# Norm arithmetic moved to GpSimd, PSUM banks split in two sets, and the state update placed before the retention output

## The chip, the cores and the metric

The kernel runs on the 8 cores of one Trainium2 chip. Each core runs the same program on its own 4,096 tokens, and no core waits for another. The metric is the device time in microseconds of the slowest core. Engines are named as in the profile: PE is TensorE, PEld its weight loads, DVE is VectorE, ACT is ScalarE, POOL is GpSimd, SP is SyncE.

## The reference

One decoder layer over `x` (4, 8192, 1024), float32. Cut to what matters:

```python
h = rmsnorm(x, pre_mix_norm)                        # x * rsqrt(mean(x^2) + EPS) * gain
q_r, k_r, v_r, g_r, q_s, k_s, v_s, gate_r, gate_s = split(h @ w_in)
# retention, 4 heads, chunks of 128 tokens; per head a state S (128 x 256)
o = (q k^T * decay) v + (q * dec) S                 # inner and cross part
S = chunk_decay * S + (k * dec)^T v                 # then carried to the next chunk
ret = silu(g_r) * (o - mean(o)) * rsqrt(var(o) + EPS)      # group norm per head
# sliding window of 128, 8 query heads on 2 kv heads, ALiBi, a sink logit per head
swa = (exp(s - penalty) @ v_s) / (sum(exp) + exp(sink))
m = sigmoid(gate_r) * (ret @ w_ret_out) + sigmoid(gate_s) * (swa @ w_swa_out)
x = x + rmsnorm(m @ w_out, post_mix_norm)
u = relu(rmsnorm(x, pre_mlp_norm) @ w_up) ** 2
x = x + rmsnorm(u @ w_down, post_mlp_norm)
```

## The kernel before, in words

A small recorder (`MK.add`) takes operations in the order in which the Python code calls it. Every engine then executes its own operations strictly in that order, and an operation waits on a semaphore for the last writer of what it reads, and for the readers of what it overwrites. So the order of the calls is the order of each engine's queue; there is no scheduler. A matmul waits for its bank to be free in the same way, and a PSUM bank is one object: a reader waits for the last matmul into the bank, whichever half it reads.

A core's work has four parts, each in chunks of 128 tokens:

- **Prefix** (32 chunks): the 4,096 tokens before the core's own. They only build the retention state S: norm, transpose, keys and values, `kv`.
- **Stage A** (32 full chunks): the whole input projection, retention and window attention. Results go to DRAM.
- **Stage B** (8 groups of 4 chunks): output projections of the two mixers, the gates, `w_out`, post norm, residual.
- **Stage C** (16 groups of 2 chunks): the MLP. `c_up` runs 16 of 32 feature tiles, then `c_prep` norms the next group, then `c_up` runs the other 16, then `c_down`.

Between the stages stands a barrier. The weights are loaded by DMAs issued from the POOL queue (`load_w`, L353, and L494/L500), with at most 12 in flight, so that queue waits for loads to land before it issues more; other POOL operations written after them come after them. The loads of inputs and all stores are issued on SP.

The order of calls of one iteration `ci` of stage A is (L789 to L811): `flush_stores`, `load(ci+3)`, `norm(ci+2)`, `scores(ci)`, `proj(ci+1)`, `tr(ci+2)`, `o_gn(ci)`, `kv(ci)`, `swaout(ci)`, `ret_tr(ci-1)`. The names that the text uses:

- `norm` (`rms_front`, L356): Square on ACT with the sum of squares, Sqrt on ACT (L361), reciprocal on DVE (L364), the scaling into `xs` on DVE (L365). `post_norm_residual` (L387) does the same after `w_out` and `w_down`, with Sqrt at L399, and adds the residual on POOL (L418).
- `scores`: one bank of retention scores, whose reader is DVE (`PT`, L653), and four banks of window scores (L663), each read by an Exp on ACT (`es`, L670). POOL multiplies `es` with the penalty into `pT` (L677); `es` has two buffers.
- `proj`: nine banks, from the q projection (L557, three groups of 32 matmuls of 128 columns) to the gates (L548, 512 columns).
- `o_gn`: two banks of retention output; on DVE the statistics (L702, L704), then Sqrt on ACT (L706), reciprocal and bias on DVE (L708, L709), the normalised `on` on ACT (L714), `ret` on DVE (L718).
- `kv`: two banks, DVE updates `S` (L633) four times, ACT casts it (L638).
- `swaout`: two banks, `bot` (numerator) and `bden` (denominator). DVE adds the sink (`dn`, L742), takes the reciprocal (L745) and multiplies with `bot` (`swaT`, L746).
- `ret_tr`: transposes `ret` through one bank; DVE copies it out (L385).

Banks are handed out in turn by `next_bank()` from all eight. An iteration of stage A takes 22, so any bank that a step writes is the one that was taken eight steps ago.

Of the kernel before, what the change touches and what calls it, by code (L numbers as in the profile page):

```python
# [281 lines left out]
def build(NT=32, NP=32, phases="PABC", dbg=False):  # L282
    nc = bass.Bass("TRN2", target_bir_lowering=False)
    mk = MK(nc)
    sb = SBAlloc(nc)
    _, cd = _consts(True)
# [46 lines left out]
    bank_ctr = [0]  # L333

    def next_bank():
        b = banks[bank_ctr[0] % 8]
        bank_ctr[0] += 1
        return b
# [48 lines left out]
    def post_norm_residual(bk0, bk1, xres, gam, xo, tag):  # L387
        ss = small(tag + "ss")
# [10 lines left out]
        mk.add("act", lambda e: e.activation(out=rs.t[:, 0:1], in_=ss.t[:, 2:3], func=AF.Sqrt, scale=1.0 / D,  # L399
                                             bias=epst.t[:, 0:1]),  # L400
               reads=[ss.b, epst.b], writes=[rs.b])
        mk.add("dve", lambda e: e.reciprocal(out=rs.t[:, 1:2], in_=rs.t[:, 0:1]), reads=[rs.b], writes=[rs.b])
# [31 lines left out]
    junk_t = sb.alloc([128, 1024], BF16, "junk")  # L434
    if "A" in phases or "P" in phases:
# [32 lines left out]
        dn2_r = [sb.alloc([128, 512], F32, "dn2") for _ in range(2)]  # L468
        swaT_r = [sb.alloc([128, 512], BF16, "swaT") for _ in range(2)]
# [213 lines left out]
        def o_gn(c):  # L683
# [3 lines left out]
            bo = [next_bank(), next_bank()]  # L687
# [12 lines left out]
            for h in range(4):  # L700
# [21 lines left out]
        def swaout(c, rp):  # L722
# [52 lines left out]
        n = len(seq)  # L775
        if n:
# [12 lines left out]
            for ci in seq:  # L789
# [27 lines left out]

    if "B" in phases:
# [298 lines left out]
```

How the kernel before makes its waits and increments, by code:

```python
        def run_engine(e, h):  # L148
            waited = {}
            def wait(sem, val):
                key = id(sem)
                if waited.get(key, 0) >= val:
                    return
                h.wait_ge(sem, val)
                waited[key] = val
            for op in self.ops[e]:
                for d in op.deps_c.values():
                    wait(prog[d.eng], d.seq)
                for d in op.deps_d:
                    wait(d.dsem, d.dval)
                if op.dma:
                    if op.dprev:
                        wait(op.dsem, op.dprev)
                    ins = op.fn(h)
                    ins.then_inc(op.dsem, 16)
                else:
                    ins = op.fn(h)
                    if op.needs_inc:
                        ins.then_inc(prog[e], 1)
            if e == "sp":
                lastval = {}
                for op in final_dma:
                    k = id(op.dsem)
                    if k not in lastval or lastval[k][1] < op.dval:
                        lastval[k] = (op.dsem, op.dval)
                for sem, val in lastval.values():
                    wait(sem, val)
```

## Time and profile before

| | |
|---|---|
| Median of 2 runs | 3298.48 us (3294.42 to 3302.55) |
| The profiled execution's own time | 3289.93 us |
| Its span, slowest core | 3288.4 us (cores 3279.5 to 3288.4) |
| Mean granted TensorE clock | 0.859 to 0.862 of full speed on the eight cores |
| PE busy | 2405.2 us, 73% of the span |
| DVE, ACT, POOL busy | 911.5, 1046.2 and 812.4 us |
| Prefix, about 0 to 290 us | of it some 93 us until all weights are in |
| Stage A to about 1400 us | 34.2 us for each full chunk |
| Stage B to about 2114 us | |
| Stage C to 3288 us | 68.4 us for each group of two chunks |

A row of the timeline gives the start in us from the span's start, the length, the engine, the line of the kernel, the operation with output and inputs, how many rows of that kind were merged (x32), and in brackets how long the engine had been idle before and what released it. Full clock of PE is written 1.00, and 0.50 is the lower level.

### The profile page before, as it was taken

To read this page: it belongs to the slowest core of one execution; us is meant where nothing else is said; L and a number is where in the kernel's file an instruction comes from. 1 tells how busy PE (TensorE), PEld (TensorE's weight loads), DVE (VectorE), ACT (ScalarE), POOL (GpSimd) and SP (SyncE) were. 2 spreads that over 40 slices of the span, in tenths; PEclk is the share of its full clock that TensorE was granted. 3 is DMA by queue.
4 is the path that set the end of the run, shared out by engine and by line. 5 is a ranking of instruction groups with operands and counts; after the bars stand their busy time and mean duration, and the time that the engine had idled before them with its cause. 6 is when DMAs were issued, how large, how long until landed. Compare 5 with 4: busy or idle time off the path is not lost.

```text
span 3288.4 us, 48001 instructions; the slowest of 8 cores (3279.5 to 3288.4 us)
## 1 busy us (share of the span) xinstructions
PE 2405.2 (73%) x16144; PEld 1446.0 (44%) x16144; DVE 911.5 (28%) x1610; ACT 1046.2 (32%) x1973; POOL 812.4 (25%) x922
## 2 busy tenths in 40 slices
PE   2788767666675666509888789447888788887888
PEld 1345444344443444304333334134555565565655
DVE  1565454444544445402222222100010100101000
ACT  1344444444444444302222222122223232233322
POOL 4000111121211212121222223332234332343333
PEclk8999878778787887759899989778999899998999
DMA  9221011010100101092233322492111111111111
GB/s 173 74 71 46 27 39 35 30 44 30 44 30 30 44 30 38 19 159 63 84 85 86 91 84 90 115 176 57 39 52 65 39 39 39 52 65 39 39 39 46
DMA packets 159807, 201.06 MB, mean 61 GB/s; under 512 B 99536, under 2 KB 106704, under 8 KB 159440
## 3 DMA queue, kind: packets, MB, share of 16 engines
q1 hardware_dynamic: 131120, 163.90, 16.1%
q0 software_dynamic: 28448, 34.09, 7.1%
q8 instruction: 135, 2.21, 0.3%
q14 instruction: 104, 0.85, 0.1%
HBM read 177.51 MB, written 54.53 MB: 71 GB/s over the span
## 4 chain that ended last, share of the span: by engine, by line
PE 54%; DMA 16%; DVE 11%; issue 8%; ACT 5%; POOL 5%; SPq 1%; DVEq 0%; another core or an unknown queue 0%; POOLq 0%; ACTq 0%
PE bank L548 14%; PE bank L1037 13%; PE bank L1013 9%; PE bank L557 7%; DMA xTg<-xT_s 3%; DVE dn L745 3%; POOL uT L1020 3%; PE bank L910 3%; DMA retTg<-retT_s 3%; PE bank L918 2%; ACT on L714 2%; PE bank L896 2%; DMA swaTg<-swaT_s 2%; DMA winA<-w_in 2%; DMA wup<-w_up 2%
## 5 line engine op out<-in xcount | busy, mean ns | idle before, releaser
L1013 PE MATMUL bank<-cxT,wup 128*128 128x256 bf16 x4096 | 478.8, 281 | 27.7 <-ACT rr L1018 20.5
L548 PE MATMUL bank<-winA,xT 128*128 128x512 bf16 (+1 forms) x2312 | 471.3, 363 | 37.3 <-ACT xT L383 24.7
L677 POOL TENSOR_TENSOR pT<-es,c_e 128x512 bf16<-128x512 f32 x128 | 187.0, 1490 | 1105.8 <-ACT es L670 1105.8
L1037 PE MATMUL bank<-wdn,uT 128*128 128x512 bf16 x2048 | 449.0, 381 | 12.4 <-DMA wdn<-w_down 12.4
L1013 PEld LDWEIGHTS bank<-cxT,wup 128*128 128x128 bf16 x4096 | 413.7, 101 | 91.1 <-issue 28.7
L1020 POOL TENSOR_TENSOR uT<-rr 128x256 bf16<-128x256 f32 x512 | 308.2, 612 | 260.2 <-ACT rr L1018 242.6
L557 PE MATMUL bank<-xT,winA 128*128 128x128 bf16 x3336 | 243.1, 247 | 135.9 <-DVE swaT L746 126.1
L548 PEld LDWEIGHTS bank<-winA,xT 128*128 128x128 bf16 x2312 | 212.3, 98 | 275.2 <-issue 50.8
L1037 PEld LDWEIGHTS bank<-wdn,uT 128*128 128x128 bf16 x2048 | 201.3, 98 | 254.1 <-issue 18.7
L557 PEld LDWEIGHTS bank<-xT,winA 128*128 128x128 bf16 x3336 | 237.8, 113 | 151.8 <-issue 151.8
L1018 ACT ACTIVATE rr<-bank 128x256 f32<-128x256 f32 x512 | 196.2, 384 | 301.5 <-POOL uT L1020 159.4
L896 PE MATMUL bank<-retTg,wro 128*128 128x512 bf16 x512 | 131.6, 404 | 154.5 <-DMA swaTg<-swaT_s 90.3
L663 PE MATMUL bank<-qsT,ksT 64*128 64x512 bf16 x128 | 72.3, 572 | 225.0 <-ACT on L714 158.7
L397 DVE TENSOR_TENSOR dss<-dss 128x1 f32<-128x1 f32 x32 | 5.1, 159 | 706.4 <-ACT junk L394 706.4
L418 POOL TENSOR_TENSOR cxo<-cxo,cxres 128x1024 f32<-128x1024 f32 x32 | 75.0, 2344 | 460.3 <-DVE cxo L406 460.3
L376 PE MATMUL bank<-ident,cxs 128*128 128x128 bf16 x256 | 32.4, 306 | 191.6 <-DVE cxs L365 149.5
L896 PEld LDWEIGHTS bank<-retTg,wro 128*128 128x128 bf16 x512 | 51.9, 102 | 222.9 <-issue 169.2
L928 POOL TENSOR_TENSOR mT<-t,t 128x512 bf16<-128x512 f32 x64 | 80.7, 1266 | 248.9 <-DVE t L926 224.1
L910 PE MATMUL bank<-xTg,wg 128*128 128x512 bf16 x512 | 128.8, 397 | 16.5 <-DVE xo L403 15.4
L418 POOL TENSOR_TENSOR xo<-xo,xres 128x1024 f32<-128x1024 f32 x32 | 75.0, 2343 | 260.1 <-DMA xres<-x 211.6
L663 PEld LDWEIGHTS bank<-qsT,ksT 64*128 64x128 bf16 x128 | 12.7, 101 | 273.7 <-issue 273.5
L924 DVE TENSOR_TENSOR t<-bank,sgr 128x512 f32<-128x512 f32 x64 | 44.2, 691 | 298.1 <-ACT sgr L922 160.9
(102 smaller groups left out, 2709.9 us busy)
## 6 DMA issues: line engine op xcount, KB each, us to landing
xin<-xprev SPq DMA_DIRECT2D x32, 512.0 KB, 3.5
xin<-x SPq DMA_DIRECT2D x32, 512.0 KB, 4.0
xres<-x SPq DMA_DIRECT2D x32, 512.0 KB, 4.1
out<-xo SPq DMA_DIRECT2D x32, 512.0 KB, 2.9
cxin<-out SPq DMA_DIRECT2D x32, 512.0 KB, 5.4
cxres<-out SPq DMA_DIRECT2D x32, 512.0 KB, 5.5
out<-cxo SPq DMA_DIRECT2D x32, 512.0 KB, 3.0
xT_s<-xT SPq DMA_DIRECT2D x32, 256.0 KB, 2.2
```

The source lines that it names most:

```text
L418: mk.add("pool", lambda e: e.tensor_tensor(out=xo.t[:], in0=xo.t[:], in1=xres.t[:], op=ALU.add), reads=[xo.b, xres.b], writes=[xo.b])
L548: ins = e.matmul(bk.t[:, boff:boff + ncols], lhsT=xT.t[:, k, :], rhs=winA.t[:, k, c0:c0 + ncols], start=(k == 0), stop=(k == 7))
L557: ins = e.matmul(bk.t[:, boff:boff + 128], lhsT=winA.t[:, k, c0:c0 + 128], rhs=xT.t[:, k, :], start=(k == 0), stop=(k == 7))
L663: mk.add("pe", (lambda g, kk, bs: lambda e: e.matmul(bs.t[:], lhsT=kk.t[g * 64:(g + 1) * 64, :], rhs=qsT.t[g * 64:(g + 1) * 64, :, :].rear ...
L677: mk.add("pool", (lambda pT, es, ec: lambda e: e.tensor_tensor(out=pT.t[:], in0=es.t[:], in1=ec, op=ALU.mult))(pT, es, ec), reads=[es.b, e ...
L745: mk.add("dve", lambda e: e.reciprocal(out=dn2.t[:], in_=dn.t[:]), reads=[dn.b], writes=[dn2.b])
L896: ins = e.matmul(bYR.t[:], lhsT=wro.t[:, k, dsl], rhs=retTg.t[:, k, :], start=(k == 0), stop=(k == 7))
L910: ins = e.matmul(bGR.t[:], lhsT=wg.t[:, k, dsl], rhs=xTg.t[:, k, :], start=(k == 0), stop=(k == 7))
L1013: ins = e.matmul(bk.t[:, 0:GT], lhsT=wup.t[:, k, ft * 128:(ft + 1) * 128], rhs=xTg.t[:, k, :], start=(k == 0), stop=(k == 7))
L1018: mk.add("act", (lambda rr, bk: lambda e: e.activation(out=rr.t[:], in_=bk.t[:, 0:GT], func=AF.Relu))(rr, bk), reads=[bk.b], writes=[rr.b])
L1020: mk.add("pool", (lambda rr, ft: lambda e: e.tensor_tensor(out=uT.t[:, ft, :], in0=rr.t[:], in1=rr.t[:], op=ALU.mult))(rr, ft), reads=[rr. ...
L1037: ins = e.matmul(bz[ct].t[:], lhsT=uT.t[:, ff, cc * 128:(cc + 1) * 128], rhs=wdn.t[:, ff, ct * 512:(ct + 1) * 512], start=(ff == 0), stop= ...
```

## The change

The Sqrt on ACT and the reciprocal on DVE of all norms become two operations on POOL: a multiply-add of the mean with EPS, and a power of -0.5. The final multiply of the window attention moves from DVE to POOL; since POOL cannot read PSUM, ACT first copies `bot` into SBUF (`botS`). In the prefix and stage A, `next_bank()` hands out only banks 0 to 3; `o_gn` always takes banks 4 and 5, `swaout` banks 6 and 7. `kv(ci)` is called before `o_gn(ci)`. Stages B and C keep all eight banks in turn.

```diff
-        b = banks[bank_ctr[0] % 8]
+        p = bank_pool[0]
+        b = banks[p[bank_ctr[0] % len(p)]]
...
@@ rms_front (post_norm_residual has the same, reading ss.t[:, 2:3])
-        mk.add("act", lambda e: e.activation(out=rs.t[:, 0:1], in_=ss.t[:, 0:1], func=AF.Sqrt, scale=1.0 / D,
-                                             bias=epst.t[:, 0:1]),
-               reads=[ss.b, epst.b], writes=[rs.b])
-        mk.add("dve", lambda e: e.reciprocal(out=rs.t[:, 1:2], in_=rs.t[:, 0:1]), reads=[rs.b], writes=[rs.b])
+        mk.add("pool", lambda e: e.tensor_scalar(out=rs.t[:, 0:1], in0=ss.t[:, 0:1], scalar1=1.0 / D, scalar2=EPS,
+                                                 op0=ALU.mult, op1=ALU.add),
+               reads=[ss.b], writes=[rs.b])
+        mk.add("pool", lambda e: e.tensor_tensor(out=rs.t[:, 1:2], in0=rs.t[:, 0:1], in1=mhalf.t[:, 0:1], op=ALU.pow),
+               reads=[rs.b, mhalf.b], writes=[rs.b])
...
+    mk.add("pool", lambda e: e.memset(mhalf.t[:], -0.5), writes=[mhalf.b])
...
@@ o_gn
-            bo = [next_bank(), next_bank()]
+            bo = [banks[4], banks[5]]
...
-            mk.add("act", lambda e: e.activation(out=rsd.t[:], in_=mv.t[:, :, 1], func=AF.Sqrt, bias=epst.t[:, 0:1]),
-                   reads=[mv.b, epst.b], writes=[rsd.b])
-            mk.add("dve", lambda e: e.reciprocal(out=rsd.t[:], in_=rsd.t[:]), reads=[rsd.b], writes=[rsd.b])
+            mk.add("pool", lambda e: e.tensor_scalar(out=nb.t[:], in0=mv.t[:, :, 1], scalar1=EPS, scalar2=None, op0=ALU.add),
+                   reads=[mv.b], writes=[nb.b])
+            mk.add("pool", lambda e: e.tensor_tensor(out=rsd.t[:], in0=nb.t[:], in1=mhalf.t[:], op=ALU.pow),
+                   reads=[nb.b, mhalf.b], writes=[rsd.b])
...
@@ swaout
-            bot = next_bank()
-            bden = next_bank()
+            bot = banks[6]
+            bden = banks[7]
...
+            mk.add("act", lambda e: e.copy(out=botS.t[:], in_=bot.t[:]), reads=[bot.b], writes=[botS.b])
             mk.add("dve", lambda e: e.reciprocal(out=dn2.t[:], in_=dn.t[:]), reads=[dn.b], writes=[dn2.b])
-            mk.add("dve", lambda e: e.tensor_tensor(out=swaT.t[:], in0=bot.t[:], in1=dn2.t[:], op=ALU.mult),
-                   reads=[bot.b, dn2.b], writes=[swaT.b])
+            mk.add("pool", lambda e: e.tensor_tensor(out=swaT.t[:], in0=botS.t[:], in1=dn2.t[:], op=ALU.mult),
+                   reads=[botS.b, dn2.b], writes=[swaT.b])
...
+        bank_pool[0] = [0, 1, 2, 3]
...
@@ the loop of stage A
+                    kv(ci, Sbf[(ci + 1) % 2])
                     o_gn(ci)
-                    kv(ci, Sbf[(ci + 1) % 2])
...
+    bank_pool[0] = list(range(8))
     if "B" in phases:
```

How this moves the instructions, at the three places on which the prediction rests. The line numbers of the changed kernel are a few higher (L656 is the old L649, L670 the old L663, L564 the old L557, L660 the old L653, L368 the old L365, L684 the old L677, L640 the old L633, L755 the old L745).

PE before, from the retention scores of a chunk to the first group of the next projection; names of tiles carry a buffer's number, and the brackets name the engines whose semaphores the instruction waits for:

```order
L649 MATMUL bank7<-qrT_25_68,krT_29_72 128x128 x3
L663 MATMUL bank0<-qsT_31_74,ksT_34_77 128x512 [waits prog_dve,prog_act]
L663 MATMUL bank1<-qsT_31_74,ksT_35_78 128x512 [waits prog_dve,prog_act]
L663 MATMUL bank2<-qsT_31_74,ksT_34_77 128x512 [waits prog_dve]
L663 MATMUL bank3<-qsT_31_74,ksT_35_78 128x512 [waits prog_dve]
L557 MATMUL bank4<-xT_22_65,winA_3_46 128x128 [waits prog_dve]
```

The same place of the changed kernel:

```order
L656 MATMUL bank1<-qrT_27_70,krT_31_74 128x128 x3
L670 MATMUL bank2<-qsT_33_76,ksT_34_77 128x512 [waits prog_act]
L670 MATMUL bank3<-qsT_33_76,ksT_35_78 128x512 [waits prog_dve]
L670 MATMUL bank0<-qsT_33_76,ksT_34_77 128x512 [waits prog_dve]
L670 MATMUL bank1<-qsT_33_76,ksT_35_78 128x512 [waits prog_dve]
L564 MATMUL bank2<-xT_25_68,winA_4_47 128x128 [waits prog_act]
```

The retention scores and the fourth window score of the same chunk now share a bank (bank 1 here). The projection's first matmul used to wait for the reader of `bot` in the previous chunk (bank 4); it now waits for an Exp on ACT.

DVE in the changed kernel, from the state update of one chunk to the retention scores of the next (the rows of the first three statistics repeat and are left out):

```order
L640 SCALAR_TENSOR_TENSOR S_57<-S_57,bank 128x256 x4
...
L711 BN_AGGR gnmv_114<-gnst_112 128x2
L717 SCALAR_TENSOR_TENSOR gnnb_118<-gnmv_114,gnrs_116 128x4
L726 TENSOR_TENSOR ret_94<-on_92,sg_88 128x1024
L750 TENSOR_TENSOR dn_104<-bank,sinkc_55 128x512
L755 RECIPROCAL dn_63_106<-dn_104 128x512
L388 COPY retT_95<-bank 128x1024
L368 SCALAR_TENSOR_TENSOR xs_64<-xin_60,frs_123,gpre_48 128x1024
L660 TENSOR_TENSOR PT_89<-bank,c_dt_49 128x512
```

`S` used to come after `ret` (L718), and `swaT` stood between the reciprocal and `retT`. `xs` stands ahead of `PT`, as before, but its factor now comes from POOL.

POOL in the changed kernel, one chunk of stage A; before, the queue held only the four `pT`:

```order
L713 TENSOR_SCALAR gnnb_75_118<-gnmv_71_114 128x4
L715 TENSOR_TENSOR gnrs_73_116<-gnnb_75_118,mhalf_3_46 128x4
L756 TENSOR_TENSOR swaT_67_110<-botS_65_108,dn2_63_106 128x512
L363 TENSOR_SCALAR frs_80_123<-fss_76_119 128x1
L366 TENSOR_TENSOR frs_80_123<-frs_80_123,mhalf_3_46 128x1
L684 TENSOR_TENSOR pT_56_99<-es_54_97,c_e_9_52 128x512
L684 TENSOR_TENSOR pT_57_100<-es_55_98,c_e_9_52 128x512
```

The norm of the chunk after next stands behind `swaT` of this one.

## Rows read from the trace of the kernel before

**Rows 1.** Windows: stretch, length, each engine's busy us (count), clock, DMA.
```profile
100.00:200.00 100.00, 87.53 (x507) 43.82 (x507) 61.42 (x116) 42.66 (x72) 0.00 (x0) 1.00 0.25 74
...
309.00:1400.00 1091.00, 715.59 (x6173) 468.65 (x6170) 515.43 (x894) 472.81 (x698) 187.05 (x128) 0.80 0.10 34
```

**Rows 2.** Timeline, one full chunk: start us, us, engine, line, operation, idle before.
```profile
507.01 0.27 PE L692 MATMUL bank<-v,PT 128*128 128x256 bf16 x1
...
507.71 0.43 DVE L702 BATCH_NORM_STATS2 gnst<-bank 128x6 f32<-128x256 f32 x1 [3.58 <-PE bank L694]
...
510.71 0.18 DVE L704 BATCH_NORM_AGGREGATE gnmv<-gnst 128x2 f32<-128x6 f32 x1
...
510.97 1.28 ACT L706 ACT_TABLE_LOAD   x1 [2.41 <-DVE gnmv L704]
...
512.95 0.16 DVE L709 SCALAR_TENSOR_TENSOR gnnb<-gnmv,gnrs 128x4 f32<-128x4 f32 x1
...
515.85 1.23 DVE L718 TENSOR_TENSOR ret<-on,sg 128x1024 bf16<-128x1024 f32 x1 [2.74 <-ACT on L714]
...
518.10 0.95 DVE L633 SCALAR_TENSOR_TENSOR S<-S,bank 128x256 f32<-128x256 f32 x2 [0.17 <-DVE S L633]
...
519.75 3.35 DVE L745 RECIPROCAL dn<-dn 128x512 f32<-128x512 f32 x1
...
520.09 1.05 ACT L359 ACTIVATE xs<-xin 128x1024 bf16<-128x1024 f32 x1
...
522.93 1.09 ACT L670 ACTIVATE es<-bank 128x512 f32<-128x512 f32 x2
...
523.28 0.69 DVE L746 TENSOR_TENSOR swaT<-bank,dn 128x512 bf16<-128x512 f32 x1 [0.17 <-DVE dn L745]
...
524.12 7.71 PE L557 MATMUL bank<-xT,winA 128*128 128x128 bf16 x104 [4.34 <-DVE swaT L746]
...
524.82 1.32 DVE L365 SCALAR_TENSOR_TENSOR xs<-xin,frs,gpre 128x1024 bf16<-128x1024 f32 x1 [0.18 <-DVE frs L364]
...
526.07 0.68 DVE L653 TENSOR_TENSOR PT<-bank,c_dt 128x512 bf16<-128x512 f32 x1
```

**Rows 3.** Small and 512-column GpSimd operations: timeline, then the page's groups.
```profile
1.05 0.10 POOL L433 MEMSET eps<- 128x1 f32 x1 [0.35 <-POOLq L283]
...
L677 POOL TENSOR_TENSOR pT<-es,c_e 128x512 bf16<-128x512 f32 x128 | 187.0, 1490 | 1105.8 <-ACT es L670 1105.8
...
L928 POOL TENSOR_TENSOR mT<-t,t 128x512 bf16<-128x512 f32 x64 | 80.7, 1266 | 248.9 <-DVE t L926 224.1
```

**Rows 4.** Timeline at the start: the last memset, the fourth prefix projection.
```profile
86.57 1.12 POOL L505 MEMSET Sbf<- 128x1024 bf16 x1
...
93.41 5.78 PE L548 MATMUL bank<-winA,xT 128*128 128x512 bf16 x24 [0.40 <-ACT xT L383]
```

**Rows 5.** Stage B: timeline of one group, then the waits (total, times, longest).
```profile
1739.31 0.75 DVE L403 SCALAR_TENSOR_TENSOR xo<-bank,brs,gpm 128x512 f32<-128x512 f32 x1 [19.09 <-DMA out<-xo]
...
1740.80 2.34 POOL L418 TENSOR_TENSOR xo<-xo,xres 128x1024 f32<-128x1024 f32 x1 [4.67 <-DMA xres<-x]
...
PE bank L896 <- DVE xo L403: 64.3, 6, 12.2
```

**Rows 6.** Timeline of one group of stage C: both norms.
```profile
2395.59 0.16 DVE L397 TENSOR_TENSOR dss<-dss 128x1 f32<-128x1 f32 x1 [11.15 <-ACT junk L394]
...
2396.64 0.75 DVE L403 SCALAR_TENSOR_TENSOR cxo<-bank,drs,gpml 128x512 f32<-128x512 f32 x1 [0.24 <-DVE drs L402]
...
2411.08 0.19 ACT L359 ACTIVATION_READ_ACCUMULATOR cxs<-cxin 128x1 f32 x1
...
2412.09 1.28 DVE L365 SCALAR_TENSOR_TENSOR cxs<-cxin,crs,gpl 128x1024 bf16<-128x1024 f32 x1 [0.17 <-DVE crs L364]
```

**Rows 7.** Timeline at the start of stage C.
```profile
2179.02 6.12 POOL L1020 TENSOR_TENSOR uT<-rr 128x256 bf16<-128x256 f32 x10
...
2232.61 7.72 PE L1037 MATMUL bank<-wdn,uT 128*128 128x512 bf16 x23 [7.99 <-DMA wdn<-w_down]
```

More of the change, by code:

```diff
@@ L333, in build @@
     bank_ctr = [0]
+    bank_pool = [list(range(8))]
     def next_bank():
-        b = banks[bank_ctr[0] % 8]
+        p = bank_pool[0]
+        b = banks[p[bank_ctr[0] % len(p)]]
         bank_ctr[0] += 1
@@ L398, in post_norm_residual @@
                reads=[ss.b], writes=[ss.b])
[L399 to L402, printed above, removed]
+        mk.add("pool", lambda e: e.tensor_scalar(out=rs.t[:, 0:1], in0=ss.t[:, 2:3], scalar1=1.0 / D, scalar2=EPS,
+                                                 op0=ALU.mult, op1=ALU.add),
+               reads=[ss.b], writes=[rs.b])
+        mk.add("pool", lambda e: e.tensor_tensor(out=rs.t[:, 1:2], in0=rs.t[:, 0:1], in1=mhalf.t[:, 0:1], op=ALU.pow),
+               reads=[rs.b, mhalf.b], writes=[rs.b])
         mk.add("dve", lambda e: e.scalar_tensor_tensor(out=xo.t[:, 0:512], in0=bk0.t[:], scalar=rs.t[:, 1:2],
@@ L434, in build @@
     junk_t = sb.alloc([128, 1024], BF16, "junk")
+    mhalf = sb.alloc([128, 4], F32, "mhalf")
+    mk.add("pool", lambda e: e.memset(mhalf.t[:], -0.5), writes=[mhalf.b])
     if "A" in phases or "P" in phases:
@@ L468, in build @@
         dn2_r = [sb.alloc([128, 512], F32, "dn2") for _ in range(2)]
+        botS_r = [sb.alloc([128, 512], F32, "botS") for _ in range(2)]
         swaT_r = [sb.alloc([128, 512], BF16, "swaT") for _ in range(2)]
@@ L744, in swaout @@
             dn2 = dn2_r[c % 2]
+            botS = botS_r[c % 2]
+            mk.add("act", lambda e: e.copy(out=botS.t[:], in_=bot.t[:]), reads=[bot.b], writes=[botS.b])
             mk.add("dve", lambda e: e.reciprocal(out=dn2.t[:], in_=dn.t[:]), reads=[dn.b], writes=[dn2.b])
-            mk.add("dve", lambda e: e.tensor_tensor(out=swaT.t[:], in0=bot.t[:], in1=dn2.t[:], op=ALU.mult),
-                   reads=[bot.b, dn2.b], writes=[swaT.b])
+            mk.add("pool", lambda e: e.tensor_tensor(out=swaT.t[:], in0=botS.t[:], in1=dn2.t[:], op=ALU.mult),
+                   reads=[botS.b, dn2.b], writes=[swaT.b])
             pending_stores.append((lambda e: e.dma_start(out=swaT_d[c], in_=swaT.t[:]), [swaT.b],
```

## The prediction, made before the change was run

> **What bounds the kernel now.** I looked first at busy time by stage. In the prefix PE is busy 88% of the time at full clock, and 36 matmuls a chunk make 507 rows in 100 us some 7.1 us a chunk; in stage A it is busy 66% at a clock of 0.80 [rows 1]. So the prefix is near PE's limit and stage A is not: 1,091 us for 32 chunks are 34.1 us each. The timeline of one full chunk shows why [rows 2]. After the retention matmuls (507.01, called T below) one chain runs on DVE and ACT: statistics, a table load of 1.28 us for Sqrt, bias, normalising, `ret`, the four updates of `S`, the sink, a reciprocal of 3.35 us, `swaT`. PE has only four small matmuls meanwhile, and starts the next projection at 524.12, T + 17.1, when `swaT` frees the bank of `bot`. From there to the next T it works without a stop (17 us). A change in stage A is therefore worth what it does to the 17.1 us.
>
> **Stage A, step by step.** With four banks in turn, every step needs the bank taken four steps ago. The fourth window score needs the bank of the retention scores, so it waits for their reader, `PT` on DVE; PE's queue is in order, and the projection stands behind it. In DVE's queue `PT` stands behind `xs`, and `xs` waits for POOL's power, which stands behind `swaT` on POOL, which waits for the reciprocal. The projection no longer waits for `bot` by its bank; it waits for the same reciprocal by way of POOL and `PT`. Let P be the time of a pair on POOL (multiply-add, wait for itself, power), and take 0.2 us for each hand-over to or from POOL (an estimate: DVE to ACT takes 0.1, 510.89 to 510.97 [rows 2], and I double it). After T, now the first matmul of `kv`:
>
> - `S` starts at +0.5 (the statistics start at +0.7 after four matmuls, here two are waited for) and takes 2.1 (two pairs of 0.95 and 0.17 between): +2.6.
> - The statistics take 3.2 (507.71 to 510.89): +5.8.
> - Hand-over, P, hand-over: +6.2 + P. Before, the table load, Sqrt and reciprocal took 2.1 here (510.89 to 512.95).
> - Bias to the end of `ret`: 4.1 (512.95 to 517.08): +10.3 + P.
> - Sink and reciprocal: 4.05 (519.05 to 523.10): +14.35 + P. This is earlier than before (+16.1) if P is under 1.7.
> - Hand-over and `swaT` on POOL. The same shape takes 1.27 and 1.49 us there [rows 3]; 1.35: +15.9 + P. It was 0.69 on DVE.
> - The norm's pair: +15.9 + 2P. Hand-over, `xs` 1.32, `PT` 0.6 (it ended at 526.75, 0.6 after `xs`): +18.0 + 2P.
> - The fourth window score and the way to the projection: 0.5. The projection starts at **+18.5 + 2P**, against +17.1.
>
> The copy `botS` lies on ACT beside the reciprocal and costs nothing; the third window score waits for `retT` (about +15.2 + P) and is no limit. Exp 3 and 4 have to wait for `pT` on POOL (two `es` buffers), now behind the norm's pair, and end near +19.7 + 2P. Their banks are wanted by the third and fourth group of the projection, 4.7 us and more after its start (7.71 us for 104 matmuls [rows 2], groups of 32), so the projection covers this. From there to the next T nothing is added.
>
> **The price of P.** The trace has no power and no small arithmetic on POOL. Below stands MEMSET of one column, 0.10 us; above, a multiply of 256 columns, 0.61 (6.12 for ten) [rows 3, 7]. With 0.17 for an operation that waits for its own engine (the gap between the two pairs of `S` [rows 2]) a pair takes 0.37 to 1.39. I take the middle, 0.9, since a power is more work than a multiply, but on 1 or 4 columns. A gain is excluded: something is issued. Nothing in the trace excludes a power that is far dearer than 0.61, which is a rival below. The Trainium skill (GPSIMD Engine Reference, section 3.1) counts POOL's arithmetic at about 2.6 cycles per element and a dispatch in tens of cycles, which would put a pair near 0.3 us; no run here shows it, and the sum would be that of the cheap case below.
> So a chunk gets longer by 1.4 + 1.8 = 3.2 us. 31 projections are started in this way: **+99 us**. By the bounds +66 to +130.
> The chunk's removed table load is in this sum at the 1.28 us of its row. The Trainium skill (ScalarE: Activation LUTs, What ACT_TABLE_LOAD costs) gives about 2.7 us. By that price the change would save 1.4 us more a chunk, 44 in all; the row decides.
>
> **The start.** The weights' loads are issued on POOL, which is free only after the last memset, at 87.69 [rows 4]. Before, norms did not need POOL: three projections were done by then, and the fourth started at 93.41. Now the first norm stands behind the loads in POOL's queue: pair and hand-over 1.1, `xs` 1.3, transpose, copy and hand-overs 2.5 bring the first projection to about 92.6. The fourth then follows three prefix chunks of 7.1 later, 113.9, plus 1.5 for the low clock after idling: +22. Three input loads of 0.5 MB no longer compete with the weights, which may bring POOL's end forward by up to 7: **+18** (range 14 to 23). In the rest of the prefix the pair lies beside a projection; I take 0.
>
> **Stage B.** `post_norm_residual` now has its pair on POOL, behind the residual add of the chunk before, and that add waits for its load. Before, the scaling of the third chunk (1739.31) waited only for an old store, and PE waited for the bank it frees, as in six groups [rows 5]. Now it comes after the second chunk's add (1740.80 to 1743.14) + P + 0.2 = 1744.2, 4.9 later; the fourth chunk is late by the same. The loads keep their pace, so this is once a group. Seven groups with merging behind: 7 × (4.0 + P) = **+35** (31 to 38). Removed table loads are not on this path.
>
> **Stage C.** Three norm chains a group hold up PE. After `w_down`, the sum ends at 2395.75 and the scaling starts at 2396.64, 0.89; in `c_prep` 2411.27 to 2412.09, 0.82, twice [rows 6]. Now each is 0.4 + P = 1.3: 3P - 1.33 = +1.4 a group, 15 groups: **+20** (-3 to +43). At its start POOL is free of loads at 2179.02 [rows 7]. Before, `c_up` had filled its banks by then; now the first norm starts there, and `c_down` is reached some 18 us later. But before, its last quarter waited for weights until 2232.61 [rows 7]; most of the delay runs into that wait: **+4** (3 to 7).
>
> **Sum.** 99 + 18 + 35 + 20 + 4 = +176. The profiled execution took 3289.9, so 3466; the median of the runs is 8.6 higher. I say **3468 us**, 5% slower.
>
> **Rivals.**
> - **Cheap pair** (P at 0.37): 66 + 18 + 31 - 3 + 3 = +115, 3405 us. For it: few columns. Against it: a power is no memset. 0.15.
> - **Dear pair** (P about 2.5): 198 + 20 + 46 + 93 + 7 = +364, 3654 us. For it: POOL's ordinary multiply is already twice as slow as DVE's, 1.27 against 0.69, and a power is a function in software. Against it: so few elements. 0.17. Already at P = 2.1 the time is 3610.
> - **Not slower**: the projection gets free of the attention's tail. If `PT` were not what holds the fourth window score (were it issued before `xs`, or its bank another), PE would start the projection once the first Exp is out: bias at 6.2 + P, normalising 2.9, `botS` 0.6, Square to the first Exp 3.1 (520.09 to 523.5, less Sqrt) [rows 2]: +12.8 + P, or 13.7. That gives 31 × -3.4 = -105 in stage A and -28 in all, 3262 us; with the cheap pair 31 × -3.9, about 3218, over 2% faster. It decides from the point where `PT` is done before +13. Against it stand the bank numbers and DVE's order as listed ahead. 0.09 within 2%, 0.04 faster.
> The forecast itself gets 0.55.
>
> **Range and chances.** The forecast's own bounds are 3405 to 3530 (P from 0.37 to 1.39). Below, the cheap case needs a little room: 3385. Above, I go to P = 2.1, about 3600, and leave out the dearer half of that rival and the cases that are not slower. 2% is 66 us, about what a measurement of this kernel tells from no change. Faster by over 2%: 0.04; within: 0.09; slower: 0.87.
>
> **What the profile after would show.** Right: in stage A the projection's first matmuls start about 0.5 us after `PT` ends, PE's longest waits there end with `PT` and `retT`, and a chunk takes 37.4 us; POOL's order is `swaT`, pair, `pT` without gaps; the first transpose comes after 87 us or somewhat earlier; stage B's waits for the scaling grow by about 5 us; stage C's group takes 69.8. The Sqrt table loads are gone. Wrong: a pair over 1.4 us, projections that start before `PT`, a prefix pitch above 7.1 (the pair would have left its cover), or a transpose before 80 us.

## The result, and the profile after

The changed kernel takes **3526.6 us** (median of 11 runs) against 3294.3 (median of 10 beside it). The ratio is **1.0685, 95% interval 1.0673 to 1.0698**: slower by 6.9%. It lies inside the range given, 59 us above the predicted time. In some runs of every kernel the cores of one die (0 to 3, or 4 to 7) show a lower granted clock and take some per cent longer; medians count all runs, ratios leave these out, and where no ratio is given, fastest runs are compared. The profiled execution's span is 3524.5 us against 3288.4.

The stages stand at these places in the two traces (us from the span's start; "projection" is the first matmul of one):

| stretch | before | after | longer by | by the medians of the 8 cores | predicted |
|---|---|---|---|---|---|
| start, to the fourth prefix projection | 93.41 | 111.96 | 18.6 | 17.6 | 18 |
| rest of the prefix, to the first full projection | 292.07 | 314.44 | 3.8 | 2.7 | 0 |
| stage A, to the last full projection (31 chunks) | 1343.91 | 1512.28 | 146.0 | 144.6 | 99 |
| to the load of B's gamma | 1400.14 | 1568.97 | 0.5 | 0 | 0 |
| stage B, to the load of C's gamma | 2114.24 | 2331.28 | 48.2 | 38.3 | 35 |
| stage C, to the end | 3288.4 | 3524.5 | 19.1 | 24.1 | 24 |

The first columns compare the slowest core of each trace, core 5 before and core 3 after. Stages B and C differ from core to core: stage B takes 710.4 to 717.9 us before and 747.1 to 762.3 after, core 3 being the longest of the eight, and stage C is longest before on core 5. So the medians of the eight cores say more of these two stages, and by them both came out within 4 us of what was predicted.

The losses stand where they were predicted, but for some 3 us in the rest of the prefix, and stage A carries nearly all of what was missed. The same two windows as in [rows 1], of the kernel after (stretch, length, busy us and count of each engine, clock, DMA):

```profile
100.00:200.00 100.00, 86.37 (x502) 43.28 (x501) 58.08 (x98) 37.05 (x56) 10.08 (x28) 1.00 0.24 74
309.00:1400.00 1091.00, 625.84 (x5539) 422.17 (x5538) 443.10 (x703) 380.99 (x563) 252.46 (x252) 0.77 0.10 30
```

In stage A PE does 5,539 matmuls where it did 6,173, at a clock of 0.77 for 0.80. Only POOL's busy time rises. One full chunk of the timeline, to be laid beside [rows 2]; its T, the first matmul of `kv`, is 600.66:

```profile
600.66 0.60 PE L634 MATMUL bank<-v,kdec 128*128 128x256 bf16 x4
...
606.12 0.18 DVE L711 BATCH_NORM_AGGREGATE gnmv<-gnst 128x2 f32<-128x6 f32 x1
606.46 0.23 POOL L713 TENSOR_SCALAR gnnb<-gnmv 128x4 f32<-128x4 f32 x1 [20.49 <-DVE gnmv L711]
606.84 1.03 POOL L715 TENSOR_TENSOR gnrs<-gnnb,mhalf 128x4 f32<-128x4 f32 x1
607.98 0.16 DVE L717 SCALAR_TENSOR_TENSOR gnnb<-gnmv,gnrs 128x4 f32<-128x4 f32 x1 [1.68 <-POOL gnrs L715]
...
613.14 3.35 DVE L755 RECIPROCAL dn<-dn 128x512 f32<-128x512 f32 x1
...
616.41 0.63 DVE L388 COPY retT<-bank 128x1024 bf16<-128x1024 bf16 x1
616.70 1.26 POOL L756 TENSOR_TENSOR swaT<-botS,dn 128x512 bf16<-128x512 f32 x1 [8.83 <-DVE dn L755]
617.18 0.58 PE L670 MATMUL bank<-qsT,ksT 64*128 64x512 bf16 x1 [12.75 <-DVE retT L388]
618.05 0.19 POOL L363 TENSOR_SCALAR frs<-fss 128x1 f32<-128x1 f32 x1
618.38 0.54 POOL L366 TENSOR_TENSOR frs<-frs,mhalf 128x1 f32<-128x1 f32 x1
618.90 5.90 POOL L684 TENSOR_TENSOR pT<-es,c_e 128x512 bf16<-128x512 f32 x4
619.18 2.06 DVE L368 SCALAR_TENSOR_TENSOR xs<-xin,frs,gpre 128x1024 bf16<-128x1024 f32 x1 [2.14 <-POOL frs L366]
...
621.16 0.68 DVE L660 TENSOR_TENSOR PT<-bank,c_dt 128x512 bf16<-128x512 f32 x1
621.99 0.58 PE L670 MATMUL bank<-qsT,ksT 64*128 64x512 bf16 x1 [4.22 <-DVE PT L660]
622.50 2.74 PE L564 MATMUL bank<-xT,winA 128*128 128x128 bf16 x24
```

Read from below: the projection at 622.50 stands behind the fourth window score, which waited 4.22 us for `PT`; `PT` stands behind `xs`, `xs` behind POOL's power, the power behind `swaT`, `swaT` behind the reciprocal. That is the predicted chain, link by link. It ends at T + 21.8; before, the projection started at T + 17.1, and 20.3 was predicted. (This chunk is a little late: over the sixth to the twenty-fourth projection the mean is T + 21.6.) Four rows of PE's waits, summed (total us, times, longest), of the kernel after:

```profile
PE bank L670 <- DVE retT L388: 375.0, 30, 12.8
PE bank L670 <- DVE PT L660: 141.5, 30, 18.0
PE bank L922 <- DVE xo L407: 102.8, 13, 13.8
PE bank L908 <- DVE xo L407: 7.3, 6, 2.3
```

The first two were named ahead of the run. The last two are stage B's. They answer to the row of [rows 5] and to a second one of the kernel before:

```profile
PE bank L910 <- DVE xo L403: 15.4, 7, 3.3
```

So stage B had two such waits a group before, about 80 us in 13 waits; now it has 110 in 19.

### The profile page after: what moved, and what is told of

It reads as the page before. It is cut to its first block, busy times and chain, and to the rows that moved or that the text cites. A ratio compares the mean times of both kernels' runs of the same rounds, so it can differ in the third digit from the quotient of the medians.

```text
span 3524.5 us, 47639 instructions; the slowest of 8 cores (3499.7 to 3524.5 us)
## 1 busy us (share of the span) xinstructions
PE 2402.9 (68%) x16144; PEld 1454.0 (41%) x16144; DVE 876.8 (25%) x1386; ACT 948.8 (27%) x1764; POOL 1011.4 (29%) x1339
## 4 chain that ended last, share of the span: by engine, by line
PE 56%; DMA 12%; DVE 9%; issue 9%; POOL 8%; ACT 3%; SPq 1%; DVEq 0%; POOLq 0%; ACTq 0%
PE bank L555 13%; PE bank L1049 13%; PE bank L1025 11%; PE bank L564 7%; DMA xTg<-xT_s 3%; DMA xres<-x 3%; DVE dn L755 3%; PE bank L922 3%; DMA retTg<-retT_s 2%; PE bank L930 2%; ACT on L722 2%; PE bank L908 2%; DMA swaTg<-swaT_s 2%; PE bank L379 2%; POOL uT L1032 2%
## 5 line engine op out<-in xcount | busy, mean ns | idle before, releaser
L670 PE MATMUL bank<-qsT,ksT 64*128 64x512 bf16 x128 | 55.7, 478 | 517.5 <-DVE retT L388 375.0
L564 PE MATMUL bank<-xT,winA 128*128 128x128 bf16 x3336 | 251.2, 252 | 6.1 <-ACT xs L361 3.7
L564 PEld LDWEIGHTS bank<-xT,winA 128*128 128x128 bf16 x3336 | 245.5, 117 | 20.4 <-issue 20.4
L670 PEld LDWEIGHTS bank<-qsT,ksT 64*128 64x128 bf16 x128 | 10.0, 97 | 550.4 <-issue 547.1
L922 PE MATMUL bank<-xTg,wg 128*128 128x512 bf16 x512 | 143.4, 430 | 103.1 <-DVE xo L407 102.8
L713 POOL TENSOR_SCALAR gnnb<-gnmv 128x4 f32<-128x4 f32 x32 | 7.3, 228 | 642.1 <-DVE gnmv L711 642.1
L684 POOL TENSOR_TENSOR pT<-es,c_e 128x512 bf16<-128x512 f32 x128 | 186.6, 1487 | 1.0 <-ACT es L677 1.0
L368 DVE SCALAR_TENSOR_TENSOR xs<-xin,frs,gpre 128x1024 bf16<-128x1024 f32 x64 | 103.9, 1624 | 165.4 <-POOL frs L366 107.7
L640 DVE SCALAR_TENSOR_TENSOR S<-S,bank 128x256 f32<-128x256 f32 x256 | 107.6, 420 | 132.1 <-PE bank L634 107.7
L934 ACT ACTIVATE sgr<-bank 128x512 f32<-128x512 f32 x64 | 38.2, 597 | 369.6 <-PE bank L922 369.6
```

The lines of the kernel that those rows point to most:

```text
L564: ins = e.matmul(bk.t[:, boff:boff + 128], lhsT=winA.t[:, k, c0:c0 + 128], rhs=xT.t[:, k, :], start=(k == 0), stop=(k == 7))
L640: mk.add("dve", (lambda h, bk: lambda e: e.scalar_tensor_tensor(out=S.t[:, h * 256:(h + 1) * 256], in0=S.t[:, h * 256:(h + 1) * 256], scal ...
L684: mk.add("pool", (lambda pT, es, ec: lambda e: e.tensor_tensor(out=pT.t[:], in0=es.t[:], in1=ec, op=ALU.mult))(pT, es, ec), reads=[es.b, e ...
L922: ins = e.matmul(bGR.t[:], lhsT=wg.t[:, k, dsl], rhs=xTg.t[:, k, :], start=(k == 0), stop=(k == 7))
```

## The experiments

All times below belong to runs beside the kernel before, which took 3294 to 3296 us at its fastest. Beside `e5`, `e8`, `e9` and `e10` it took 3340 at its fastest, so for these four no ratio is given. The pitch of a chunk is taken in stage A between the sixth and the twenty-fifth full projection; before it is 34.16 us, after 38.84.

### e1_banks8: the change with all eight banks in turn

```diff
-            bo = [banks[4], banks[5]]
+            bo = [next_bank(), next_bank()]
-            bot = banks[6]
-            bden = banks[7]
+            bot = next_bank()
+            bden = next_bank()
-        bank_pool[0] = [0, 1, 2, 3]
```

> The changed kernel with only the bank split undone: all eight banks in turn, in stage A too; norms on POOL, botS and the new order stay. Theory (the bank shared by the retention scores and the fourth window score holds PE): the projection then waits only for botS, about T + 11.6 instead of T + 21.8 (T: first matmul of the state update), a chunk takes 28.7 to 30 us instead of 38.8, and the whole 3200 to 3260 us, faster than both kernels. Rival (the added POOL steps themselves are the cost, the banks do little): a chunk stays near 38 us and the whole above 3450.

Measured: 3326.7 us, ratio 1.0046 (1.0008 to 1.0083), pitch 32.43. The split of the banks is where most of the loss comes from: 6.4 us a chunk go with it. But it is not the whole gain expected (28.7 to 30 us a chunk). The projection now starts at T + 10.9 (11.6 expected) and stops inside for the same `PT`, by 2.7 us at the median, for its bank is the one that the retention scores had eight steps ago (timeline of `e1_banks8`):

```profile
605.88 5.94 POOL L684 TENSOR_TENSOR pT<-es,c_e 128x512 bf16<-128x512 f32 x4
606.18 2.06 DVE L368 SCALAR_TENSOR_TENSOR xs<-xin,frs,gpre 128x1024 bf16<-128x1024 f32 x1 [2.16 <-POOL frs L366]
608.16 0.68 DVE L660 TENSOR_TENSOR PT<-bank,c_dt 128x512 bf16<-128x512 f32 x1
608.99 0.61 PE L564 MATMUL bank<-xT,winA 128*128 128x128 bf16 x8 [2.10 <-DVE PT L660]
```

### e5_split_alone: the kernel before with the split of the banks alone

The edit is `e1_banks8` the other way round, made on the kernel before: four banks in turn, 4 and 5 for `o_gn`, 6 and 7 for `swaout`.

> The kernel before with the bank split alone: banks 0 to 3 in turn in prefix and stage A, banks 4 to 7 fixed for the retention and attention outputs; norms, swaT and order as before. Theory (the fourth window score shares its bank with the retention scores and waits for PT, which stands last on DVE): PT ends near T + 19.8, the projection starts near T + 20.3 instead of T + 17.1, 37.3 us a chunk, about 3395 us. So the split alone would cost some 100 us. Rival (the split only frees the projection, the POOL steps cost): a chunk at or under 34 us, 3290 or less.

Measured: pitch 37.55 us (37.3 expected), fastest run 3411.4. The split alone costs 3.4 us a chunk, 105 in 31, with all norms as they were and nothing moved to POOL.

### e3_scores_first: the change with the scores issued ahead of the norm

```diff
-                if ci + 2 <= last:
-                    norm(ci + 2)
                 if ci >= 0:
                     scores(ci, R[ci - 1])
+                if ci + 2 <= last:
+                    norm(ci + 2)
```

> The changed kernel with one swap: scores(ci) is called before norm(ci+2), so PT stands ahead of xs on DVE and pT ahead of the norm's pair on POOL; banks stay split. Theory (PT behind xs behind POOL is the gate): the fourth window score comes right after retT, the projection at about T + 17.7 instead of T + 21.8, some 34.7 us a chunk and 3395 us. Rival (the reader of the retention scores is not what PE waits for): within 20 us of 3525.

Measured: 3402.6 us (fastest), pitch 34.49, as the theory had it. The wait for `PT` is gone; `PT` now follows `retT` at once (timeline of `e3_scores_first`):

```profile
588.74 0.63 DVE L388 COPY retT<-bank 128x1024 bf16<-128x1024 bf16 x1
...
589.29 0.67 DVE L660 TENSOR_TENSOR PT<-bank,c_dt 128x512 bf16<-128x512 f32 x1
589.52 1.17 PE L670 MATMUL bank<-qsT,ksT 64*128 64x512 bf16 x2 [12.46 <-DVE retT L388]
...
590.62 7.24 PE L564 MATMUL bank<-xT,winA 128*128 128x128 bf16 x104
...
596.43 1.28 DVE L368 SCALAR_TENSOR_TENSOR xs<-xin,frs,gpre 128x1024 bf16<-128x1024 f32 x1 [6.47 <-POOL frs L366]
```

So the order of scores and norm decides what the split costs: -4.35 us a chunk, and with the scores first the changed kernel's stage A is nearly as fast as before (34.16). The swap acts on POOL's queue too, where `pT` now comes ahead of the pair, and `xs` is back at 1.28 us; the 4.35 holds all of this.

### e4_swat_dve: the change with `swaT` on DVE, without `botS`

```diff
-            mk.add("act", lambda e: e.copy(out=botS.t[:], in_=bot.t[:]), reads=[bot.b], writes=[botS.b])
-            mk.add("pool", lambda e: e.tensor_tensor(out=swaT.t[:], in0=botS.t[:], in1=dn2.t[:], op=ALU.mult),
-                   reads=[botS.b, dn2.b], writes=[swaT.b])
+            mk.add("dve", lambda e: e.tensor_tensor(out=swaT.t[:], in0=bot.t[:], in1=dn2.t[:], op=ALU.mult),
+                   reads=[bot.b, dn2.b], writes=[swaT.b])
```

> The changed kernel with swaT back on DVE reading PSUM, and no botS; all else stays. Theory: the norm's pair on POOL then waits only for Square and is done before the reciprocal ends, xs follows retT at once; 0.9 more on DVE, 2.6 to 3 less of waiting: 1.7 us a chunk, 50 in all, about 3475. Rival (swaT on POOL is hidden): no change or slower, 3525 to 3550.

Measured: 3488.8 us, ratio 1.0569 (1.0541 to 1.0598), pitch 37.54: 1.3 us a chunk, where 1.7 were expected. The multiplication's way over POOL lies in the chain, as the prediction had it, but that is not all that the edit undoes: the pair is now done before the reciprocal ends, and `xs` takes 1.28 us for 2.06. The projection starts 2.1 us earlier in a typical chunk (`xs` has 0.8 of that), and from there to the next T it takes 0.8 longer, which no run here explains.

### e2_sqrt_norms: the change with all norms back on ACT and DVE

The edit puts the lines with `AF.Sqrt` and the reciprocal back in `rms_front`, `post_norm_residual` and `o_gn`; banks, `swaT` on POOL and order stay.

> The changed kernel with all norm factors back on ACT (Sqrt) and DVE (reciprocal); bank split, botS, swaT on POOL and the order stay. Theory (start 18, prefix 4, stage B 48, stage C 19 are due to the norm pairs, and in stage A they take about 2 us of a chunk, since xs need not wait for swaT on POOL): 18 + 4 + 48 + 19 + 65 = 154 less, about 3370. Rival (stage A's loss is all from the pairs): a chunk near 34.5 us and the whole near 3300.

Measured: 3412.2 us (fastest), pitch 37.55; start and stage B are nearly back (first full projection at 295.54 for 292.07; stage B 715.1 by the median of the cores, for 713.2). Expected was 3370; it comes out 42 higher. In stage A the pairs on POOL cost only 1.3 us a chunk more than Sqrt, since Sqrt with its table loads costs nearly as much in the same chain. The rest fits the banks: the pitch is that of `e5_split_alone`, to the hundredth. That it is so exact is chance, for the parts differ: the projection starts at T + 19.8 here and at T + 20.6 there, and takes 17.7 and 17.0 to the next T.

### e8_pn_sqrt: the change with only post_norm_residual's pair put back

> The changed kernel with post_norm_residual alone back on ACT and DVE (stages B and C); rms_front, the group norm, banks and order stay. Theory (stage B's 48 us come from the pair that stands behind the residual add on POOL): stage B back to 714 to 717 us, stage C 0.4 us a group less, 54 in all, about 3470 us. Rival (stage B is longer for another reason, as the DMAs or the clock): within 15 us of 3525.

Measured: 3474.1 us (fastest), 3470 expected. Stage B takes 710.6 us by the median of the cores, against 751.5 after and 713.2 before, and stage C 1185.8 against 1192.4: the pair behind POOL's residual add is all of stage B's loss.

### e11_bots and e12_bots_kv: the early copy of `bot`, in the kernel before

```diff
+            mk.add("act", lambda e: e.copy(out=botS.t[:], in_=bot.t[:]), reads=[bot.b], writes=[botS.b])
-            mk.add("dve", lambda e: e.tensor_tensor(out=swaT.t[:], in0=bot.t[:], in1=dn2.t[:], op=ALU.mult),
-                   reads=[bot.b, dn2.b], writes=[swaT.b])
+            mk.add("dve", lambda e: e.tensor_tensor(out=swaT.t[:], in0=botS.t[:], in1=dn2.t[:], op=ALU.mult),
+                   reads=[botS.b, dn2.b], writes=[swaT.b])
```

`e12_bots_kv` has this too:

```diff
-                    o_gn(ci)
                     kv(ci, Sbf[(ci + 1) % 2])
+                    o_gn(ci)
```

> The kernel before with one thing changed: ScalarE copies the sink-and-window PSUM tile to SBUF as soon as it is complete (its 600 ns lie where ScalarE waits) and VectorE's multiplication to swaT reads the copy. Theory: the PSUM buffer of swaT's source no longer waits for the whole statistics chain on VectorE, so TensorE's matmul that is next on that buffer starts some 4.6 us earlier in each full chunk: projection at T+12.5 instead of T+17.1, pitch of a chunk about 29.8 us instead of 34.2, 31 chunks: about 3155 us. Rival: the wait there is for the gated output of the norm and not for that buffer, the pitch stays at 34.2 and the time at about 3294 us.

> As e11_bots, and the next chunk's kv step is issued ahead of o_gn as in the change. Theory: the order alone then lets TensorE run the kv matmuls while VectorE works on the statistics; it adds about 1 us a chunk to what e11_bots gives: 3125 to 3130 us. Rival: the order does nothing once the buffer is free, within 10 us of e11_bots.

Measured: `e11_bots` **3197.9 us, ratio 0.9679** (0.9650 to 0.9709), pitch 30.72. One copy on an idle ACT makes the kernel before 3.2% faster. The wait of 126 us for `swaT` in the waits page of the kernel before

```profile
PE bank L557 <- DVE swaT L746: 126.1, 29, 4.7
```

has become one of 30 for the copy in that of `e11_bots`:

```profile
PE bank L558 <- ACT botS L747: 30.3, 29, 1.3
```

Expected were 3155 us: the pitch is 0.9 above the 29.8 worked out. The projection starts at T + 13.8 and not at T + 12.5, for on ACT the copy stands behind the cast of `S`, which waits for DVE's four updates. That is 28 of the 43 us missed; stage B adds little (715.0 us by the median of the cores for 713.2; the slowest core took 728), and the rest stays open. `e12_bots_kv` has a ratio of 0.9713 (0.9669 to 0.9757) and a pitch of 30.63, where 3125 to 3130 us were expected: the order of `kv` and `o_gn` alone is worth nothing (the rival's case). With it the projection does start earlier, at T + 11.2, but it then stops inside, before its 65th matmul, by 1.5 us in the mean, and nothing is left.

### e9_combo, its repeat, and e10_combo_sqrt: what the parts are worth together

`e9_combo` is the changed kernel with eight banks in turn, scores ahead of the norm, and Sqrt again in `post_norm_residual`, in the prefix, in the first two chunks of stage A and in stage C; the pairs of stage A, `botS`, `swaT` on POOL and `kv` first stay. `e10_combo_sqrt` has Sqrt in stage A too.

> The changed kernel with all eight banks in turn, scores(ci) called before norm(ci+2), post_norm_residual and the norms of the prefix and stage C back on ACT and DVE; in stage A the pairs on POOL, botS, swaT on POOL and the state update first stay. Theory (the early state update and botS let the projection start at T + 10.8 once neither the shared bank nor PT holds it): 28.7 us a chunk, about 3130 us, 5% faster than the kernel before. Rival (given back: xs now waits on DVE for a pair that stands behind all four pT on POOL, and qdT and krT behind it free their banks late): 31 us a chunk or more, over 3200.

> As the last one, but with every norm factor, also in stage A, on ACT (Sqrt) and DVE; only swaT is on POOL. Theory: Sqrt costs a table load on the chain to the projection and one behind the Exps, but xs waits less: 29 us a chunk, about 3140 us. Rival (the group norm's pair on POOL is worth its place): 1.5 us a chunk and 45 us more than the last one.

> The kernel of e9_combo once more, to get its ratio to the kernel before with an interval: 3111 us, a ratio of 0.945.

Measured: `e9_combo` 3111.4 us at its fastest (another run 3113.6), `e10_combo_sqrt` 3155.1. The repeat took 3200.2 us at its fastest and gives no ratio (3111.4 by 3294.3 would be 0.944, an estimate across two chips). On its cores 4 to 7, at a granted clock of 0.88, the spans are 3094.5 to 3112.5 us, and on core 5 the pitch is 28.27. This is the fastest version found. Its timeline on that core:

```profile
589.14 0.60 PE L639 MATMUL bank<-v,kdec 128*128 128x256 bf16 x4
...
598.48 0.58 PE L675 MATMUL bank<-qsT,ksT 64*128 64x512 bf16 x1 [5.56 <-ACT on L727]
599.55 0.58 ACT L759 COPY botS<-bank 128x512 f32<-128x512 f32 x1
...
599.79 0.58 PE L675 MATMUL bank<-qsT,ksT 64*128 64x512 bf16 x1 [0.73 <-ACT on L727]
600.31 5.04 PE L569 MATMUL bank<-xT,winA 128*128 128x128 bf16 x64
```

The projection starts at T + 11.2 (10.8 in most chunks), with the reciprocal, `swaT` and `PT` still to come, and nothing of the sink's tail stands in front of PE. Against `e10_combo_sqrt` the two pairs of stage A on POOL pay a little here. Its 3155.1 us come from cores 0 to 3, where the granted clock was 0.863 to 0.873 and the pitch reached 30.4. On its cores 4 to 7, at 0.88 as in the repeat, the pitch is 28.7 and the spans are 3111.6 to 3116.7 us. So the pairs are worth 0.45 us a chunk, about 14 us, and the theory (29 us a chunk) came nearer than its rival. With the banks split the same pairs cost 1.3 us a chunk (`e2_sqrt_norms`).

### e13_combo_dve: e9_combo with `swaT` on DVE, from the copy

> e9_combo with one difference: the multiplication to swaT runs on VectorE from the SBUF copy instead of on GpSimd. Theory: with eight banks in turn and the scores first nothing on TensorE waits for swaT, so the engine that makes it is worth within 15 us: 3100 to 3130 us. Rival: swaT on GpSimd delays its transposes (1.26 us a chunk in the chain); then this is some 39 us shorter, 3070 us.

Measured: **3156.6 us, ratio 0.9552** (0.9523 to 0.9581), pitch 29.6 to 29.9. Neither theory expected this: it is 38 us slower than `e9_combo`, fastest run against fastest, and 1.3 us a chunk. The timeline of one of its cores shows why:

```profile
609.57 6.48 PE L569 MATMUL bank<-xT,winA 128*128 128x128 bf16 x64
...
611.50 5.40 POOL L689 TENSOR_TENSOR pT<-es,c_e 128x512 bf16<-128x512 f32 x4 [5.54 <-ACT es L682]
...
614.47 1.31 DVE L761 TENSOR_TENSOR swaT<-botS,dn 128x512 bf16<-128x512 f32 x1 [0.17 <-DVE dn L760]
615.70 0.68 DVE L394 COPY retT<-bank 128x1024 bf16<-128x1024 bf16 x1
...
616.52 2.39 PE L569 MATMUL bank<-xT,winA 128*128 128x128 bf16 x40 [0.47 <-DVE retT L394]
```

The theory had `retT` behind nothing that matters. But `retT` stands behind `swaT` on DVE, `swaT` takes 1.31 us beside POOL's `pT` (0.69 in [rows 2]), and the 65th matmul of the projection waits for `retT`, by 0.5 us here and by 1.0 to 2.1 in the four chunks after. With `swaT` on POOL that wait is 0 to 0.5.

## Why the prediction was right, and by how much it was off

**The mechanism** held at the start, in stage A and in stage C, and in stage B in part. Split alone costs 3.4 us a chunk (`e5_split_alone`), scores first undoes 4.35 (`e3_scores_first`), `swaT` on DVE 1.3, of which the shorter `xs` is a part (`e4_swat_dve`). Two of the four signs that the prediction called wrong did appear, both small: a pair over 1.4 us (the group norm's, 1.41) and a prefix pitch above 7.1 (7.20). And the sum itself gives 3466 us for the profiled execution, so 3474 or 3475 with the 8.6 for the median; why 3468 was said, the prediction does not tell. The rival "not slower" named the point on which it all turns, `PT` issued ahead of `xs` or in another bank; `e3_scores_first` and `e1_banks8` did just that. They fell short of its 3262 us, for it left out that eight banks in turn put `PT`'s wait inside the projection, and that scores first still leaves `retT` in front.

**The price P** of the norm's pair was taken as 0.9; it measures 0.87 (618.05 to 618.92). A middle between far bounds came out well, and it did so partly by luck: the parts are 0.19, a gap of 0.14 and 0.54. The group norm's pair, on four columns, was priced by the same P and takes 1.41 (606.46 to 607.87). The estimate near 0.3 us for a pair, which the prediction sets beside its cheap case, is not borne out. From the groups of the trace after, by line and shape:

```profile
L366 POOL TENSOR_TENSOR frs<-frs,mhalf 128x1 f32<-128x1 f32 x64 | 36.0, 563 | 9.5
L715 POOL TENSOR_TENSOR gnrs<-gnnb,mhalf 128x4 f32<-128x4 f32 x32 | 33.2, 1036 | 4.8 <-POOL gnnb L713 0.2
```

**The step that failed in size** is "The norm's pair: +15.9 + 2P. Hand-over, `xs` 1.32, `PT` 0.6": `xs` takes 2.06. The 1.32 was read in a chunk where `xs` starts just before the first `pT` ends (it ran from 523.79 for 1.27 us). The next chunk of the kernel before has the longer one already:

```profile
559.36 2.20 DVE L365 SCALAR_TENSOR_TENSOR xs<-xin,frs,gpre 128x1024 bf16<-128x1024 f32 x1 [0.18 <-DVE frs L364]
```

In the changed kernel the end of the pair releases `pT` on POOL and `xs` on DVE together, so they meet in nearly every chunk. With 0.5 from the group norm's pair and 0.74 from `xs` the projection starts 1.3 us later than worked out in the mean chunk (T + 21.6 for 20.3). The chunk shown has 0.3 more between the bias on DVE and `ret` (607.98 to 611.21, 3.23 us; 2.90 in [rows 2]); in the others it is 2.95. From the projection's start to the next T it takes 17.2 us for 17.0, where nothing was to be added. Together 1.5: 31 × 1.5 = 47, which is the difference between 99 and 146.

**The start** came to 18.6 for 18: first transpose at 85.63, POOL's last memset over at 82.8 (87.7 in [rows 4]), so POOL's end did come forward, by 5. **The prefix** was taken at nothing, with the pair beside a projection; the split of the banks there was left out. Each projection waits 0.98 us, for 0.81 before, and now for the reader of a bank:

```profile
183.97 5.34 PE L555 MATMUL bank<-winA,xT 128*128 128x512 bf16 x24 [0.98 <-DVE S L640]
```

The pitch of a prefix chunk is 7.20 us for 7.04. With eight banks in turn and the pair on POOL it is 7.09 (`e1_banks8`), with the split alone 7.15 (`e5_split_alone`): two thirds of the loss are the banks, one third is the pair.

**Stage B**: the size of the wait was right, its place only in part, and its after-effect was left out. The windows of the whole stage, first of the kernel before, then of the one after:

```profile
1400.14:2114.24 714.10, 525.91 (x2304) 230.42 (x2304) 147.84 (x256) 148.56 (x304) 173.73 (x130) 0.86 0.36 91
```

```profile
1568.97:2331.28 762.31, 538.96 (x2304) 232.56 (x2304) 142.56 (x224) 121.67 (x257) 197.60 (x194) 0.84 0.34 85
```

PE's idle time grew from 188.2 to 223.4 us, by 35.2 (32 by the medians of the cores), where 35 were predicted. But the same 2,304 matmuls keep PE busy for 13.0 us longer (9.4 by the medians), at a granted clock of 0.84 for 0.86. One group after shows where:

```profile
2003.57 2.34 POOL L422 TENSOR_TENSOR xo<-xo,xres 128x1024 f32<-128x1024 f32 x1 [18.50 <-DMA xres<-x]
2005.99 0.19 POOL L402 TENSOR_SCALAR brs<-bss 128x1 f32<-128x1 f32 x1
2006.33 0.55 POOL L405 TENSOR_TENSOR brs<-brs,mhalf 128x1 f32<-128x1 f32 x1
```

```profile
2007.95 3.57 PE L922 MATMUL bank<-xTg,wg 128*128 128x512 bf16 x8 [12.08 <-DVE xo L407]
2011.32 3.19 PE L930 MATMUL bank<-xTg,wg 128*128 128x512 bf16 x8
2015.08 1.89 PE L908 MATMUL bank<-retTg,wro 128*128 128x512 bf16 x8 [0.58 <-DVE xo L407]
...
2022.27 3.57 PE L922 MATMUL bank<-xTg,wg 128*128 128x512 bf16 x8 [4.44 <-DVE xo L407]
```

The pair stands behind the residual add, which waited 18.5 us for its load. Eight matmuls take 1.89 us at a granted clock of 1.00 (2.4 GHz) and 3.57 after each of the two long waits, at 0.50 (1.2 GHz). Before, a group had two waits and two slow stretches as well:

```profile
1747.13 3.19 PE L910 MATMUL bank<-xTg,wg 128*128 128x512 bf16 x8 [2.83 <-DVE xo L403]
```

What grew is mostly not the wait of 9 to 12 us at the head of a group, on which the prediction looked (11.3 to 13.8 now; 64.3 us in six before, 74.6 after, and on most other cores less), but the ones behind it: 15 us in seven before, 36 in thirteen after. That the sum came to the 35 predicted is partly luck. The slow stretches grew with them: 183 matmuls of this stage take over 0.5 us each, for 125 before, and 58 more at some 0.2 us are the 13. A wait of PE is worth its length and the slow stretch behind it.

**Stage C** took 24.1 us more by the medians of the cores, as predicted. (The 19.1 of the slowest cores are less because core 5 before has the longest stage C of the eight, 1174.1 us, for a median of 1168.3.) In `c_prep` the gap from the sum to `xs` went from 0.82 to 1.29, in the post norm that from the add to the scaling from 0.90 to 1.22. That is 2 × 0.47 + 0.32 = 1.3 us a group, 19 in fifteen, where 1.4 a group was worked out; what is left for its start is some 5, for 4.

## What to carry over

A fixed home for some PSUM tiles shortens the rotation for all the others: before splitting banks, list for every step who last read the bank that it gets, and where that reader stands in its engine's queue. An operation that frees a bank belongs ahead of the next chunk's work on its engine, and a copy on an idle engine frees one sooner than the end of a long chain (3.2% here for one line). Moving small work to an engine is priced by what stands before it in that engine's queue, as stage B shows, and less by its own time. And two traces are compared by the same measure on all cores: the slowest core of one is not the slowest of the other, and stage B looked 10 us worse for it.

## What the runs showed of the hardware

- Powers on POOL: 0.55 us on one column, 1.04 on four; a multiply-add 0.19 and 0.23, about 0.15 for the wait between the two.
- A multiplication on DVE whose inputs both lie in SBUF, issued while POOL is in `pT`, was slower, and so was one `pT` of the four. This was so before the change too: the mean `pT` of 1.49 us in [rows 3] is three of 1.27 and one of 2.25. In the window 400 to 1300 us of the kernel after (durations in ns: least, median, greatest):

```profile
L368 DVE SCALAR_TENSOR_TENSOR xs<-xin,frs,gpre x23: 1706/2058/2064, 424.5 to 1280.1; 128x1024 bf16<-128x1024 f32 x23
```

```profile
L684 POOL TENSOR_TENSOR pT<-es,c_e x92: 1251/1260/2257, 424.2 to 1284.5; 128x512 bf16<-128x512 f32 x92
```

  In `e3_scores_first`, where the two don't meet, the same window has `xs` at 1.28 us throughout and no `pT` above 1.29 us. The excess fits one waiting for the other: `xs` starts 0.28 us after a `pT` of 1.26 and lasts 0.77 longer than alone, the next `pT` lasts 1.0 longer. The Trainium skill (page "SBUF — State Buffer", section "SBUF: two separate sides") says that DVE, in an operation with two SBUF inputs, and GpSimd, in one that reads SBUF, share one pair of ports, and that whichever starts first has it for its whole instruction while the other is blocked. These rows agree but for some 0.2 us: `xs` would be held for the 0.97 that the `pT` had to go, and is longer by 0.77. `swaT` on DVE shows the same from the other side: 0.69 us with one input in PSUM, 1.31 with both in SBUF beside `pT` (`e13_combo_dve`), and 0.69 with both in SBUF while POOL was idle (`e11_bots`, 29 of 32).
